# Recurrent mixer of a two-layer encoder: evacuations of three products merged over rows of masks, two later ones split by bank over two engines

## What was changed

Steps 0, 1 and 2: the tiles that an evacuation writes are laid side by side (`AB`, `CK`, two places of `NR`), the masks stand in the order in which they are needed, with rows of 1 and -1 among them, and one multiplication by a row of masks brings over two or three products. Step 7: VectorE copies one whole bank and ScalarE the other, in place of three copies by ScalarE, and VectorE waits for both before its addition. Step 8: VectorE brings over two chunks of each group and ScalarE the other two, where ScalarE had all four. `blk` moves into the part of the constants that is loaded in each layer.

```diff
-        VECTOR_STAGES = (0, 1, 2, 3, 4, 5, 6, 7, 9, 10)
+        VECTOR_STAGES = tuple(range(BATCH))
...
-        def mask_in(m):
-            o = COFF["masks"] + CH * m
-            return cst[:, o:o + CH].unsqueeze(1).unsqueeze(1).broadcast_to([P, 2, 2, CH])
+        def masks_in(first, step, n):
+
+            at = COFF["masks_before"]
+            row = cst[:, at:at + 11 * CH].rearrange("p (m t) -> p m t", t=CH)
+            end = first + n * step
+            return row[:, first:end if end >= 0 else None:step, :].unsqueeze(1).broadcast_to([P, 4, n, CH])
+
+        def slots(b, a, n):
+
+            return ps[:, b:b + 2, :].rearrange("p b (j w) -> p (b j) w", w=256)[:, :, CH * a:CH * a + CH * n]\
+                .rearrange("p v (a t) -> p v a t", t=CH)
...
+        def of_chunks(t, g, r):
+
+            return t[:, 4 * g + r:4 * g + 4:2, :, :].rearrange("p j a t -> p j (a t)")
+
+        def of_head(b, a, n):
+
+            return ps[:, b, 0:384].rearrange("p (j w) -> p j w", w=192)[:, :, CH * a:CH * a + CH * n]
...
-                    m = into_pairs(g, 192, 0, 192, part(F, BETA), parts(F, ALPHA, 3))
+                    m = into_pairs(g, 192, 0, 256, part(F, BETA), parts(F, ALPHA, 3))
...
 (ScalarE, batch)
                 elif s == 7:
-                    sa.copy(outer(sq_b[:, h, :]), quad(o, 256, 192)).then_inc(*ra_.inc(l, "turned", q, g))
-                    sa.copy(outer(sq_a[:, h, :]), quad(o, 256, 0))
-                    m = sa.copy(outer(Q[:, h, :, :].rearrange("p c a t -> p c (a t)")), quad(o, 256, 64, 128))
+                    m = sa.copy(of_chunks(QM, g, 1), ps[:, o + 1, :].rearrange("p (j w) -> p j w", j=2))
                 elif s == 8:
-                    sa.copy(inner(sq_c[:, h, :]), quad(o, 192, 0))
-                    m = sa.copy(inner(NR[:, h, 1:3, :].rearrange("p v a t -> p v (a t)")), quad(o, 192, 64, 128))
+                    sa.copy(CK[:, 4 * g + 2:4 * g + 4, SQ, :], of_head(o + 1, 0, 1))
+                    m = sa.copy(NR[:, 4 * g + 2:4 * g + 4, 0:2, :].rearrange("p v a t -> p v (a t)"), of_head(o + 1, 1, 2))
...
 (VectorE, batch)
-                if s == 7:
-                    ve.wait_ge(*ra_.at(l, "turned", q, g))
-                else:
-                    ve.wait_ge(*rp.at(*k, s, g))
+                ve.wait_ge(*rp.at(*k, s, g))
...
                 if s == 0:
-                    TT(inner(sq_a[:, h, :]), quad(o, 192, 0), mask_in(up[0]), M)
-                    TT(inner(btok_Mrb[:, h, 1, :]), quad(o, 192, 64), mask_in(up[3]), M)
-                    m = ve.tensor_copy(inner(btok_Mrb[:, h, 0, :]), quad(o, 192, 128))
+                    m = TT(AB[:, h, :, :], slots(o, 0, 3), masks_in(*BLOCK_MASKS[d]), M)
                 elif s == 1:
-                    TT(inner(Q[:, h, 0, :]), quad(o, 192, 0), mask_in(up[2]), M)
-                    TT(inner(Mrk[:, h, :]), quad(o, 192, 64), mask_in(up[3]), M)
-                    m = ve.tensor_copy(inner(ktok[:, h, :]), quad(o, 192, 128))
+                    m = TT(CK[:, h, :, :], slots(o, 0, 3), masks_in(*STRICT_MASKS[d]), M)
                 elif s == 2:
-                    TT(inner(sq_b[:, h, :]), quad(o, 128, 64), mask_in(low[0]), M)
-                    TT(inner(NR[:, h, 0, :]), quad(o, 128, 64), mask_in(low[1]), M)
-                    TS(inner(NR[:, h, 1, :]), quad(o, 128, 0), -1.0, None, M)
-                    m = TT(X, sq_a[:, h, :], eye_b(4), AD)
+                    TT(sq_b[:, h, :].unsqueeze(2), slots(o, 1, 1), masks_in((LOW_D, UP_D)[d], 1, 1), M)
+                    TT(NR[:, h, 1:3, :], slots(o, 0, 2), masks_in(*OFF_MASKS[d]), M)
+                    m = TT(run, AB[:, h, SQ, :], eye_b(4), AD)
...
                 elif s == 7:
-                    m = TT(NR[:, h, 0, :], sq_b[:, h, :], eye_b(4), AD)
+                    step(ve.tensor_copy(of_chunks(QM, g, 0), ps[:, o, :].rearrange("p (j w) -> p j w", j=2)))
+                    ve.wait_ge(*ra_.at(*k, s, g))
+                    m = TT(NR[:, h, OFF, :], QM[:, h, X, :], eye_b(4), AD)
+                elif s == 8:
+                    ve.tensor_copy(CK[:, 4 * g:4 * g + 2, SQ, :], of_head(o, 0, 1))
+                    m = ve.tensor_copy(NR[:, 4 * g:4 * g + 2, 0:2, :].rearrange("p v a t -> p v (a t)"), of_head(o, 1, 2))
```

More of the change, by code:

```diff
@@ L108 @@
     NSMALL += _n
-CCOLS = [("masks", 512), ("ident", 128), ("ones", 128), ("blk", 128), ("eye", 64)]
+CCOLS = [("blk", 128), ("masks_before", 384), ("ones", 128), ("masks_after", 192), ("ident", 128), ("eye", 64)]
 COFF = {}
@@ L115 @@
     NCONST += _n
-LOW_D, LOW_O, UP_D, UP_O, LOW_S, UP_S, LOW_I, UP_I = range(8)
+LATE_CONSTANTS = COFF["ones"]
+UP_O, MINUS, LOW_O, UP_S, UP_D, UP_I, ONE, ONE_TOO, LOW_I, LOW_D, LOW_S = range(11)
+BLOCK_MASKS = ((UP_D, 1, 3), (LOW_D, -1, 3))
+STRICT_MASKS = ((UP_S, 2, 3), (LOW_S, -2, 3))
+OFF_MASKS = ((MINUS, 1, 2), (MINUS, -1, 2))
 HCOLS = [("forward", 2560), ("inverse", 2560), ("decay", 1536), ("z", 768)]
@@ L216, in build @@
         cst = fix("cst", [P, NCONST])
-        assert fix.at - table_at == 4 * (NSMALL + NCONST) and NSMALL + 512 == 8 * P
+        assert fix.at - table_at == 4 * (NSMALL + NCONST) and NSMALL + LATE_CONSTANTS == 8 * P
         Z = fix.at
@@ L290, in build @@
         rt = Region(rw.at, LIMIT)
-        sq_b, sq_c, ktok, Mrk = [rw(n, [P, CHUNKS, CH]) for n in ["sq_b", "sq_c", "ktok", "Mrk"]]
-        btok_Mrb = rw("btok_Mrb", [P, CHUNKS, 2, CH])
+        AB, CK = [rw(n, [P, CHUNKS, 3, CH]) for n in ["sqa_Mrb_btok", "sqc_Mrk_ktok"]]
         rt.end = rw.at
@@ L308, in build @@
         NR = rb("NR", [P, CHUNKS, 3, CH])
-        Q = rb("Q", [P, CHUNKS, 2, CH])
-        M2X = rb("M2X", [P, CHUNKS, 2, CH])
-        sq_a = rb("sq_a", [P, CHUNKS, CH])
+        QM = rb("Q_M2_X", [P, CHUNKS, 4, CH])
+        sq_b = rb("sq_b", [P, CHUNKS, CH])
         DEAD = rb.at
@@ L320, in build @@
         ALPHA, RHO, EYE, BETA = range(4)
+        SQ, ROWS, TOKENS = range(3)
+        M2, X = 2, 3
+        OFF = 2
         aft = Region(Z_AFTER + 2 * TILE, LIMIT)
@@ L425, in k_ra @@
                     for g in range(GROUPS):
-                        if s == 7:
-                            out += [("turned", q, g)]
                         if s in ACT_STAGES:
@@ L866, in load_small @@
                 sp.dma_start(small[:, :], small_d[l]).then_inc(s_small, 16)
-                sp.dma_start(cs("masks"), const_d[:, COFF["masks"]:COFF["masks"] + 512]).then_inc(s_masks, 16)
+                sp.dma_start(cst[:, 0:LATE_CONSTANTS], const_d[:, 0:LATE_CONSTANTS]).then_inc(s_masks, 16)
             load_tile(0)
@@ L874, in _ @@
             load_tile(2)
-            sp.dma_start(cst[:, 512:], const_d[:, 512:]).then_inc(s_const, 16)
+            sp.dma_start(cst[:, LATE_CONSTANTS:], const_d[:, LATE_CONSTANTS:]).then_inc(s_const, 16)
             for l in L:
@@ L1271, in batch @@
                     pe.wait_ge(*ra_.at(l, "b", q - 1, BATCH - 1, g))
+                sq_a, sq_c = part(AB, SQ), part(CK, SQ)
                 if s == 0:
-                    m = into_pairs(g, 192, 0, 192, part(F, BETA), parts(F, ALPHA, 3))
+                    m = into_pairs(g, 192, 0, 256, part(F, BETA), parts(F, ALPHA, 3))
                 elif s == 1:
-                    m = into_pairs(g, 192, 0, 192, one(kap), parts(F, ALPHA, 3))
+                    m = into_pairs(g, 192, 0, 256, one(kap), parts(F, ALPHA, 3))
@@ L1276, in batch @@
                 elif s == 2:
-                    m = into_pairs(g, 128, 0, 128, part(F, ALPHA), parts(F, EYE, 2))
+                    m = into_pairs(g, 128, 0, 256, part(F, ALPHA), parts(F, EYE, 2))
                 elif s == 3:
-                    inside(g, 0, 64, 0, one(sq_b), one(sq_a))
-                    inside(g, 1, 64, 0, one(sq_a), one(sq_b))
-                    m = inside(g, 1, 64, 256, part(Q, 0), vv)
+                    inside(g, 0, 64, 0, one(sq_b), sq_a)
+                    inside(g, 1, 64, 0, sq_a, one(sq_b))
@@ L1282, in batch @@
+                    m = inside(g, 1, 64, 256, sq_c, vv)
                 elif s == 4:
-                    inside(g, 0, 128, 0, one(sq_c), parts(M2X, 0, 2))
-                    m = inside(g, 1, 64, 0, part(M2X, 0), one(sq_c))
+                    inside(g, 0, 128, 0, sq_c, parts(QM, M2, 2))
+                    m = inside(g, 1, 64, 0, part(QM, M2), sq_c)
                 elif s == 5:
-                    inside(g, 0, 64, 0, one(sq_b), part(M2X, 1))
-                    m = inside(g, 1, 64, 0, one(sq_a), one(sq_b))
+                    inside(g, 0, 64, 0, one(sq_b), part(QM, X))
@@ L1288, in batch @@
+                    m = inside(g, 1, 64, 0, sq_a, one(sq_b))
                 elif s == 6:
-                    m = inside(g, 0, 64, 0, one(sq_c), part(M2X, 1))
+                    m = inside(g, 0, 64, 0, sq_c, part(QM, X))
                 elif s == 7:
-                    out_of_pairs(g, 64, 192, 256, part(NR, 0), part(M2X, 1))
-                    m = out_of_pairs(g, 192, 0, 256, part(M2X, 1), parts(NR, 0, 3))
```

(66 more changed lines are left out.)

## What the kernel has to compute

```python
def encoder_layer(x, lp):
    x = x + 0.5 * swiglu(rms_norm(x, lp['norm_ffn1']), lp['ffn1_w_in'], lp['ffn1_w_out'])
    h = rms_norm(x, lp['norm_mix'])
    pa, pb, pc = jnp.split(h @ lp['w_in'], [A_COLS, A_COLS + B_COLS], axis=-1)
    ya = rwkv7_mixer(pa, lp)
    ...
    x = x + jnp.concatenate([ya, yb, yc], axis=-1) @ lp['w_out']
    return x + 0.5 * swiglu(rms_norm(x, lp['norm_ffn2']), lp['ffn2_w_in'], lp['ffn2_w_out'])

def wkv7_scan(r, decay, k, v, kk, a, reverse):
    def step(s, inp):
        r_t, w_t, k_t, v_t, kk_t, a_t = inp
        s = (s * w_t[:, :, None, :]
             - jnp.einsum('bhij,bhj->bhi', s, kk_t)[..., None] * (kk_t * a_t)[:, :, None, :]
             + v_t[..., None] * k_t[:, :, None, :])
        return s, jnp.einsum('bhij,bhj->bhi', s, r_t)
    ...
```

## Where the time went without the edit

| | |
|---|---|
| time, median of 3 runs | 3335.96 us |
| the profiled execution's span | 3341.8 us (its own time is not given apart from the three: 3340.79, 3335.96, 3335.18) |
| TensorE matmul busy | 3229.7 us (97%), 25596 instructions |
| VectorE busy | 2441.0 us (73%), 4488 instructions |
| ScalarE busy | 1296.1 us (39%), 2435 instructions |
| chain that ended last | PE 87%, DVE 8%, issue 2%, ACT 1% |
| 806 to 937 us, the passes of layer 0 from the first to the last one's start | PE 119.57 us, DVE 110.31, ACT 56.49 of 131.00; granted clock 0.99 |

### Profiler output for the unedited kernel

One profiled execution on the slowest core, in us unless ns is written; L12 is line 12 of the kernel. 1 busy time (PEld: TensorE's weight loads), 2 busy tenths in 40 slices (PEclk: granted clock), 3 DMA queues, 4 the chain that ended last, 5 costly groups with the idle time before them and its releaser, 6 DMA issues.

```text
span 3341.8 us, 62748 instructions
## 1 busy us (share of the span) xinstructions
PE 3229.7 (97%) x25596; PEld 3036.0 (91%) x25596; DVE 2441.0 (73%) x4488; ACT 1296.1 (39%) x2435; POOL 86.1 (3%) x116
## 2 busy tenths in 40 slices
PE   8999999999988999999999999999999889999998
PEld 7999999888776999999989999998877669999997
DVE  6877777654879577677887877776458876776766
ACT  5333334222445443333543343342134634333333
POOL 0001100000000000000001000000000000000000
PEclk9999999999999999999999999999999989999999
DMA  3222223221042222222222312232300521122221
GB/s 111 70 84 77 88 70 120 74 100 66 4 153 108 76 64 70 66 75 65 75 70 81 94 57 84 82 117 70 120 24 22 199 80 50 61 71 76 67 76 70
DMA packets 89262, 266.27 MB, mean 80 GB/s; under 512 B 10152, under 2 KB 18472, under 8 KB 87696
## 3 DMA queue, kind: packets, MB, share of 16 engines
q1 hardware_dynamic: 84656, 248.35, 22.6%
q0 software_dynamic: 4320, 13.91, 1.4%
HBM read 232.33 MB, written 29.88 MB: 78 GB/s over the span
## 4 chain that ended last, share of the span: by engine, by line
PE 87%; DVE 8%; issue 2%; ACT 1%; DMA 1%; SPq 0%; POOL 0%; DVEq 0%; ACTq 0%
PE ps L1031 51%; PE ps L1111 36%; DMA wring<-wa 1%; DVE wl L2417 1%; PE ps L1607 0%; DVE sc L3070 0%; DMA x<-xT 0%; DVE uv L3022 0%; DVE gl L2611 0%; DVE x L2320 0%; DVE M2X L2793 0%; ACT sqb L1718 0%; DVE sc L3081 0%; DVE olocal L2919 0%; DVE Mrk L2780 0%
## 5 line engine op out<-in xcount | busy, mean ns | idle before, releaser
L1111 PE MATMUL ps<-gh,wh 128*128 128x384 f32 x2488 | 839.1, 337 | 24.2 <-DVE gl L2616 13.7
L1111 PE MATMUL ps<-gh,wl 128*128 128x384 f32 x2488 | 834.5, 335 | 0.0
L1111 PE MATMUL ps<-gl,wh 128*128 128x384 f32 x2488 | 834.5, 335 | 0.0
L1111 PEld LDWEIGHTS ps<-gh,wh 128*128 128x128 f32 x2488 | 468.9, 188 | 33.1 <-issue 10.5
L1031 PE MATMUL ps<-act_high,wh 128*128 128x384 f32 x1408 | 478.4, 340 | 2.0 <-DVE act_low L2483 2.0
L1031 PE MATMUL ps<-act_high,wl 128*128 128x384 f32 x1408 | 471.9, 335 | 0.0
L1031 PE MATMUL ps<-act_low,wh 128*128 128x384 f32 x1408 | 471.8, 335 | 0.0
L1111 PEld LDWEIGHTS ps<-gl,wh 128*128 128x128 f32 x2488 | 469.2, 189 | 0.5
L1111 PEld LDWEIGHTS ps<-gh,wl 128*128 128x128 f32 x2488 | 469.1, 189 | 0.0
L2320 DVE SCALAR_TENSOR_TENSOR x<-ps,x 128x384 f32<-128x384 f32 x416 | 227.1, 554 | 225.1 <-PE ps L1031 224.6
L1739 ACT CAST wh<-wring 128x512 fp32r<-128x512 f32 (+2 forms) x260 | 183.2, 706 | 466.3 <-PE ps L1031 389.7
(11 more groups left out here) (306 smaller groups left out, 4973.0 us busy)
## 6 DMA issues: line engine op xcount, KB each, us to landing
wring<-wa SPq DMA_DIRECT2D x244, 512.0 KB, 3.5
wring<-wa SPq DMA_DIRECT2D x128, 256.0 KB, 2.6
wring<-wa SPq DMA_DIRECT2D x64, 192.0 KB, 2.3
bias<-bias SPq DMA_DIRECT2D x24, 512.0 KB, 7.6
conv_q_k<-stage SPq DMA_DIRECT2D x28, 384.0 KB, 2.5
kern_rows<-kst POOLq DMA_DIRECT2D x24, 256.0 KB, 3.4
outT<-x SPq DMA_DIRECT2D x2, 3072.0 KB, 9.7
kern<-kern_rows SPq DMA_DIRECT2D x12, 512.0 KB, 7.2
```

The costliest lines, as they stand in the source:

```text
L1111: m = pe.matmul(out, lhs[a], rhs[b], start=start and n == 0, stop=stop and n == 2, skip_group_check=onto)
```

## Forecast, written ahead of the run

The prediction took VectorE, in strict program order, and TensorE as nearly full in the chunk solve. Six passes at 15.6 us plus 1.6 for the last passes gave +17, taken as +15: 3351 us, range 3336 to 3362.

## Timing with the edit

New time over old: 1.0043, so close to no change.

| | before | after |
|---|---|---|
| time, median | 3338.38 us (4 runs, 3335.18 to 3340.85) | 3354.39 us (4 runs, 3351.88 to 3356.32) |
| ratio, 95% interval | | 1.0043 (1.0029 to 1.0057) |
| span of the profiled execution | 3341.8 us | 3351.8 us (its time 3353.57) |
| VectorE busy | 2441.0 us, 4488 instructions | 2462.1 us, 4440 instructions |
| ScalarE busy | 1296.1 us, 2435 instructions | 1276.9 us, 2387 instructions |

The account below looks back on a forecast made before the run.

Parts of the forecast that it names:

- The main cause: Steps 5 to 9: VectorE has no gap while making the next pass's features, so copies taken from unawaited ScalarE add work.
- Program order: Chunk solve of the recurrent mixer: VectorE works strictly in program order and is nearly full; no separate size given.
- The added work in steps 7 and 8: Copies on VectorE: about 0.67 us in step 7, 0.20 and 0.33 in step 8; three groups make 3.6 us.
- The last pass of each layer: VectorE has other work there, so half the added cost is taken: 2 x (1.8 - 1.0) = 1.6 us.
- The saving of the merge: Steps 0 to 2: merging saves 0.13 us in steps 0 and 1 each, 0.07 in step 2; 1.0 us a pass.
- The sum: Whole kernel: 15.6 us for six passes plus 1.6 gives +17; some vanishes in step 10 waits, so +15.
- The other side: Shorter awaited evacuation, added copies fall into VectorE's waits; only 8 x 1.0 us saved remain, 3328 us; faster by over 0.2%: 0.15.

## Looking back

### Why the prediction was right, and where its terms were not

- **The main cause** was said rightly: steps 7 and 8 moved evacuations from ScalarE, for which little waited, to VectorE, which in the passes that prepare the next one's features (0 to 2 of the four in each layer) has no free time there and works in program order. With both splits undone and the merged evacuations of steps 0 to 2 kept, the kernel took 3336.9 us against 3354.4 with the whole change, so the split cost 17.5 us. Where most of VectorE's feature work in passes 1 and 2 was left out, the same split changed the time from step 3 to step 10 in these passes by +0.06 and -0.10 us instead of +3.4 and +2.4. (Times from step to step run here from VectorE's first operation of the one to its first of the other.)
- **Program order** shows in the traces. In the kernel after, pass 1 of the first layer, ScalarE starts its half of the first group's step-7 bank pair at 870.60 us, VectorE its half of the same product only at 872.68, after the features before it in its list:

```profile
870.60 0.59 ACT L2042 COPY Q_M_X<-ps 128x512 f32<-128x512 f32 x1
...
872.68 0.68 DVE L2805 COPY Q_M_X<-ps 128x512 f32<-128x512 f32 x1
```

  The Trainium skill, "PSUM — Partial Sum Buffer", section "Engine vs sequencer instructions", says that the queues of ScalarE, VectorE and GpSimd are strictly first in, first out; the 2.08 us between the two halves agree with it.
- **The added work in steps 7 and 8** was forecast at 3.6 us a pass where features are made. From step 7 to step 9 it measured 3.76 us (8.32 against 4.56), by parts 1.58 for step 8 and 2.17 for step 7, each measured with the other put back. Over steps 3 to 10, against the kernel with the merge alone, it came to 3.4 us in passes 0 and 1 but 2.4 in pass 2 (28.33 against 25.92). There the kernel without the split had waits after step 9 that the late VectorE filled: from step 9 to step 10 it took 4.01 us, with the split 2.72. So the six passes cost 18.5 us where 21.6 were forecast.
- **The last pass of each layer** was forecast to bear half of the added work, 1.8 us. From step 3 to step 10 it bore -0.3 us in the first layer (28.15 against 28.45) and +0.2 in the second (28.68 against 28.44), which is nothing clear: no features are made there, and before the change VectorE stood waiting in that place, for ScalarE's copies ahead of the first addition of step 7 (so ScalarE was waited for there) and 4.4 us for TensorE ahead of step 9:

```profile
957.35 0.42 DVE L2795 TENSOR_TENSOR NR<-sq_b,cst 128x256 f32<-128x256 f32 x1 [0.98 <-ACT sq_b L2021]
...
964.27 0.69 DVE L2797 TENSOR_TENSOR Q<-NR,ps 128x512 f32<-128x512 f32 x1 [4.41 <-PE ps L1031]
```

- **The saving of the merge** was mis-sized: 1.0 us a pass was forecast, eight passes 8 us. With the merge alone the kernel took 3336.9 us, ratio to the kernel before 0.9993 (0.9983 to 1.0003), so it saved at most a few us and perhaps none. The step that failed was to take a shorter VectorE for a shorter path. In steps 0 and 1 VectorE had short waits for TensorE among its work; as its operations shrank, the waits grew, in pass 1 from 0.81 and 0.09 us to 0.94 and 0.48. Steps 0 to 2 became 0.45 us shorter instead of 1.0, and steps 3 to 10 took 0.12 us longer, which leaves 0.33 us a pass.
- **The sum came out by luck in part: two terms erred against each other.** The split was forecast at 6 x 3.6 + 2 x 1.8 = 25 us and cost 17.5; the merge was to return 8 and returned some 1.4 (3338.2 us before, timed along with it, less 3336.9). So +15 was forecast and +16 measured, with the direction and the mechanism right and the merge's part several times too large.
- **The other side**, that the added copies fall into VectorE's waits and the kernel takes 3328 us, is what happens to the copies in the last passes and where the features are left out; it was wrong of the six passes that make features.

With step 8 alone put back to ScalarE, steps 3 to 10 were 1.6 us shorter than with both splits in pass 0, but only 0.3 in pass 1 (24.63 and 26.29 us, against 26.22 and 26.62). As far as that trace shows, TensorE's clock made the difference. In pass 1 the granted clock was 0.50 (the 1.2 GHz level) from 874.4 to 877.4 us, while TensorE made the products of steps 8 and 9; in pass 0, in the same place, from 834.0 to 837.4, it was 1.00. The same products took 0.62 us in pass 0 and 1.09 in pass 1, and VectorE then waited 0.44 us for TensorE ahead of step 9:

```profile
834.12 0.62 PE L1050 MATMUL ps<-Q_M_X,NR 64*64 64x128 f32 x16
...
874.26 1.09 PE L1050 MATMUL ps<-Q_M_X,NR 64*64 64x128 f32 x16
```

The second layer's pass 1 shows the same (0.50 from 2526.4 to 2529.4 us). TensorE had waited 0.73 and 1.03 us for VectorE just ahead of that place in pass 0, and 0.81 and 1.03 in pass 1, so what made the clock fall in the one and not in the other stays open.

### What to carry to other kernels

Before work is split between two engines, look at the receiving engine's timeline in that very stage: if it runs there without idle time and other work stands between the evacuations, the moved work is paid nearly in full (3.4 of 3.8 us a pass here), even when the average share (73% here) promises room. A saving on an engine that waits now and then inside a stage can be worth less than its operations lose, since its waits grow (here 0.45 of 1.0 us a pass was left). Price each by the time between two fixed points of the chain, over all passes with and without the neighbouring work, not by busy time.

### What the runs showed that was not expected

An interval on one engine can mislead even where the theory is right: where most of the feature work was left out, steps 7 to 9 of pass 1 were 1.31 us longer with the split, while steps 3 to 10 differed by 0.06, because the split moved the start of step 7 and not the end of the chain. And the costs of the two splits do not simply add. By the kernels' times, 4.4 and 10.3 us alone and 17.5 together, the difference is hardly clear of the spread; the traces show it in pass 0, where steps 3 to 10 grow by 1.25 us with step 8 split, 1.84 with step 7 and 3.43 with both. From step 9 to step 10 the pass takes 2.74 us without a split and 2.40 or 2.41 with either or both: a late VectorE fills the same 0.34 us of waiting, and with both splits it can do so only once.
